# Loading each group of three weight units by two DMAs of 64 partitions, from two queues

## The chip, the cores and the metric

The kernel runs on all 8 cores of one Trainium2 chip, in one launch. Each core computes its own part and none sends anything to another. The metric is the device time of the slowest core, in microseconds (us).

## The reference

One transformer block on a sequence of 256 tokens with a model width of 2048, all in float32:

```python
xn = rms_norm(h, norm_mix_g)
proj = xn @ w_in                      # q, k, v of two mixers, and two gates
o_a = mixer_a(...)                    # windowed attention, 16 query heads, 2 key heads, with sinks
o_b = mixer_b(...)                    # chunked attention, 16 heads, relative bias
merged = sigmoid(g_a) * (o_a @ w_branch_a) + sigmoid(g_b) * (o_b @ w_branch_b)
h = h + merged @ w_out
hn = rms_norm(h, norm_ffn_g)
h = h + (silu(hn @ w_ffn_gate) * (hn @ w_ffn_up)) @ w_ffn_down      # inner width 5632
```

## The kernel before

Each core takes one chunk of 64 tokens and one half of the 2048 output columns, and streams nearly all of the weights from device memory. The stream is cut on the host into 208 units of 128 partitions x 2048 elements (1 MB each), laid out in the order of use: the projection first, then the branch matrices, w_out, gate and up, and down.

A unit goes through three engines, in steps numbered like the units. ScalarE (ACT) copies it into a rounded high part (`split_hi`, line 487, `w_hi`, three places, `HI_SLOTS`). VectorE (DVE) subtracts that from the unit and leaves the low part in place (`split_lo`, line 678, `w_lo` is the same memory as `raw`). TensorE (PE) multiplies with both parts (`multiply_own`, line 925 in most blocks) and then counts `unit_used` up by one. Each engine has its own instruction list, written out in the order of steps; semaphores are the only tie between engines. Beside the split, ACT's list holds the evictions, exponentials and copies of that step.

Arriving units lie in `raw`, nine places of one unit (`SLOTS`). Units 0 to 80 and 198 to 207 are loaded one at a time (line 404, the last three in pieces at line 407). Units 81 to 197 (`TRIPLES`) are loaded in 39 groups of three, each with one DMA (line 398): 128 partitions with 24 KB each, into three neighbouring places. All of these DMAs are issued by SyncE (SP), which does little else. Before the group at unit u, SP waits until `unit_used` reaches u - 6, that is until the three units that held these places have been multiplied:

```python
if u in TRIPLES:
    if u % 3 == 0:
        sp.wait_ge(unit_used, u - SLOTS + 3)
```

ACT waits for a unit's data in `split_hi`, after it has waited for a free place in `w_hi`, which is until `unit_used` reaches u - 2:

```python
if u >= HI_SLOTS:
    act.wait_ge(unit_used, u - HI_SLOTS + 1)
```

For a unit of a group the data's semaphore is `triple_landed` of its place (`unit_landed`, lines 311 to 313): a DMA adds 16 when it has landed, and a place is used again by every third group.

Of the kernel before, what the change touches and what calls it, by code (L numbers as in the profile page):

```python
# [13 lines left out]
P = 128  # L14
# [17 lines left out]
UNIT = UNIT_KT * COLS  # L32
SLOTS = 9
HI_SLOTS = 3
# [3 lines left out]
TRIPLES = range(81, 198)  # L38
# [107 lines left out]
def build(nc, xT, small, bias_in, w, w_triples, out):  # L146
# [12 lines left out]
    with ExitStack() as ctx:  # L159
# [7 lines left out]
        def at(name, shape, offset, dt=F32):  # L167
            return nc.alloc_sbuf_tensor_at(name, shape, dt, offset=offset)
# [4 lines left out]
        def sem(name):  # L173
            return ctx.enter_context(nc.semaphore(name))
# [3 lines left out]
        raw = at("raw", [P, SLOTS, UNIT], o_raw)  # L178
# [77 lines left out]
        triple_landed = [sem(f"triple_landed{i}") for i in range(SLOTS // 3)]  # L256
# [5 lines left out]
        hi_ready, lo_ready, unit_used = sem("hi_ready"), sem("lo_ready"), sem("unit_used")  # L262
# [23 lines left out]
        def groups(n):  # L286
            return slice(n * GROUP, (n + 1) * GROUP)
# [4 lines left out]
        def raw_unit(tile, u):  # L292
            return tile[:, u % SLOTS, :]

        def pieces(u):


            if u < NU - HALVED:
                return [(slice(0, UNIT), u)]
            number = u + (u - (NU - HALVED))  # L300
            count = 4 if u >= NU - QUARTERED else 2
            width = UNIT // count
            return [(slice(i * width, (i + 1) * width), number + i) for i in range(count)]

        def of_own(u):

            return u if u < TRIPLES[0] else u - len(TRIPLES)

        def unit_landed(u):

            if u in TRIPLES:
                place = u % SLOTS // 3
                return triple_landed[place], 16 * sum(v % SLOTS // 3 == place for v in range(TRIPLES[0], u + 1, 3))
            return landed[u % SLOTS], 16 * sum(v not in TRIPLES for v in range(u % SLOTS, u + 1, SLOTS))

        def two_pairs():

            return bank[VALUES][:, 0:2 * P].rearrange("p (j q) -> p j q", j=2)
# [49 lines left out]
        def rows_at(step, offset):  # L368

            found = [(r, b, t) for b in blocks for t, r in b.rows.items() if b.last + b.lag + t + offset == step]  # L370
            return [(b, t) for _, b, t in sorted(found, key=lambda x: x[0])]

        def own_at(step, offset):


            b = ending.get(step - offset)
            return b if b is not None and b.own is not None else None
# [3 lines left out]
        @block.sync  # L381
        def _(sp):

            for i in range(X_PARTS):
                sp.dma_start(x[:, i * X_KT:(i + 1) * X_KT, :].rearrange("p k s -> p (k s)"), xT[i]).then_inc(x_landed[i], 16)
                if i == 0:
                    sp.dma_start(consts[:, 0:IDENT], small[:, 0:IDENT]).then_inc(gains_landed, 16)
            sp.dma_start(ident, small[:, IDENT:SMALL]).then_inc(small_landed, 16)
            for u in range(NU):
                if u == BIAS_A_AT:  # L390
                    sp.dma_start(bias[:, 0:BIAS_B], bias_in[:, 0:BIAS_B]).then_inc(bias_a_landed, 16)
                if u == BIAS_B_AT:
                    sp.dma_start(bias[:, BIAS_B:], bias_in[:, BIAS_B:]).then_inc(bias_b_landed, 16)
                if u in TRIPLES:
                    if u % 3 == 0:
                        sp.wait_ge(unit_used, u - SLOTS + 3)
                        place = u % SLOTS
                        sp.dma_start(raw[:, place:place + 3, :].rearrange("p u c -> p (u c)"),
                                     w_triples[(u - TRIPLES[0]) // 3][:, 0:3 * UNIT]).then_inc(triple_landed[place // 3], 16)
                    continue  # L400
                if u >= SLOTS:
                    sp.wait_ge(unit_used, u - SLOTS + 1)
                if u < NU - HALVED:
                    sp.dma_start(raw_unit(raw, u), w[of_own(u)][:, 0:UNIT]).then_inc(landed[u % SLOTS], 16)
                    continue
                for cs, n in pieces(u):
                    sp.dma_start(raw_unit(raw, u)[:, cs], w[of_own(u)][:, cs]).then_inc(half_landed[n - (NU - HALVED)], 16)
            pieces_out = [groups(n) for n in range(OB - 1)]
            pieces_out += [slice(OT - GROUP, OT - 2), slice(OT - 2, OT)]
            for n, gs in enumerate(pieces_out):  # L410
                sp.wait_ge(out_ready, n + 1)
                sp.dma_start(out[:, gs, :], outT[:, gs, :]).then_inc(out_stored, 16)
            sp.wait_ge(out_stored, 16 * len(pieces_out))
# [55 lines left out]
        def _(act):  # L469
# [9 lines left out]
            def split_hi(u):  # L479
                if u >= HI_SLOTS:  # L480
                    act.wait_ge(unit_used, u - HI_SLOTS + 1)
                for cs, n in pieces(u):
                    if u < NU - HALVED:
                        act.wait_ge(*unit_landed(u))
                    else:
                        act.wait_ge(half_landed[n - (NU - HALVED)], 16)
                    A(w_hi[:, u % HI_SLOTS, cs], raw_unit(raw, u)[:, cs], ACT.Copy).then_inc(hi_ready, 1)  # L487

            def take_rows(b, t):

                r = b.rows[t]
                if r == 0:
                    act.wait_ge(x_rs_ready, 1)
                if r >= 2:
                    act.wait_ge(rows_turned, r - 1)
                if r >= 1:
                    act.wait_ge(row_ss_ready, r)
                if b.own is not None:
                    act.wait_ge(sums_turned, b.own + 1)
                    src = bank[b.turn_bank]  # L500
                    A(rows[:, r % 2, :], src[:], ACT.Copy)
                    A(rows_sq[:], src[:], ACT.Square).then_inc(rows_out, 1)
                    return
                act.wait_ge(unit_used, b.last + 1)
                width = b.cols // 2 if b.kind == "kv" else COLS
                src, rs = bank[row_banks(b)[t]], x_rs[:, 1 + t:2 + t]
                A(rows[:, r % 2, 0:width], src[:, 0:width], ACT.Copy, scale=rs)
                if b.kind == "kv":
                    v = src[:, width:2 * width].rearrange("p (h d) -> p h d", h=KVH)
                    A(v_a[:, :, 0, :], v, ACT.Copy, scale=rs)  # L510
                    A(v_a[:, :, 1, :], v, ACT.Copy, scale=rs)
                A(rows_sq[:, 0:width], src[:, 0:width], ACT.Square, scale=rs).then_inc(rows_out, 1)  # L512

            def take_v(b, t):
                act.wait_ge(unit_used, b.last + 1)
                A(v_b[:, t, b.n * COLS:(b.n + 1) * COLS], bank[row_banks(b)[t]][:], ACT.Copy,
                  scale=x_rs[:, 1 + t:2 + t]).then_inc(v_out, 1)
# [98 lines left out]
            for step in range(STEPS):  # L616
                if step < NU:
                    split_hi(step)
                for b, t in rows_at(step, ROW_TAKE):
                    take_rows(b, t)  # L620
                for t in range(2):
                    b = ending.get(step - ROW_TAKE - t)
                    if b is not None and b.kind == "vb":
                        take_v(b, t)
                for b, t in rows_at(step, ROW_KEEP):
                    take_turned_rows(b, t)
                b = own_at(step, NEXT_HI)
                if b is not None:
                    to_hi(b)
                b = own_at(step, READ_ACT)  # L630
                if b is not None:
                    take_turned(b)
                b = own_at(step, TAKE)
                if b is not None:
                    take_sums(b)
                if step - EXP in pair_at:
                    exp_scores(pair_at[step - EXP])
                if step - COPY_PROBS in pair_at:
                    copy_probT(pair_at[step - COPY_PROBS])
                if step - HEADS_HI in pair_at and pair_at[step - HEADS_HI] % 2:  # L640
                    heads_to_hi(pair_at[step - HEADS_HI])
                if step == last_gb.last + READ_ACT:
                    open_gates()
# [513 lines left out]
```

## Time and profile before

| | us |
|---|---|
| median of the timed runs (672.87 and 673.49) | 673.18 |
| the profiled execution | 671.34 |
| its span on the slowest core | 669.6 |
| PE busy | 575.6 (86%) |
| DVE busy | 527.7 (79%) |
| ACT busy | 474.8 (71%) |
| POOL busy | 43.5 (6%) |

The profiled execution's time is 1.74 us longer than its span; that lies around the instructions. A busy time is the sum over an engine's instructions, and engines overlap. The DMA's load isn't in the table: 222.57 MB were moved in the span, at a mean of 332 GB/s.

### The profile page before, as it was taken

How to read it: one execution, taken by the hardware profiler on the slowest of the kernel's cores; microseconds unless marked ns; L12 is line 12 of the kernel's file. 1: busy time of each engine (PE TensorE's matmuls, PEld its weight loads, DVE VectorE, ACT ScalarE, POOL GpSimd, SP SyncE). 2: the span in 40 equal slices, each digit the busy share in tenths (PEclk: the TensorE clock that was granted, in tenths of full speed). 3: DMA queues.
4: the chain of work that ended last, by engine and by line, in shares of the span. 5: the costliest groups of instructions: out<-in, count | busy, mean ns of one | idle time of the engine just before them, and what ended most of it. 6: DMA issues, size and time to landing. Idle time of an engine off the chain costs nothing.

```text
span 669.6 us, 6891 instructions; the slowest of 8 cores (667.1 to 669.6 us)
## 1 busy us (share of the span) xinstructions
PE 575.6 (86%) x2666; PEld 447.7 (67%) x2666; DVE 527.7 (79%) x406; ACT 474.8 (71%) x434; POOL 43.5 (6%) x38
## 2 busy tenths in 40 slices
PE   7999999999999979788787887778777878977796
PEld 7787877887877768566565565556555755754586
DVE  4877787888889969788886877777787777787796
ACT  6667766777799988666775856766677765677675
POOL 2503220124000000000010000000000000000000
PEclk9999999999999989889999988999998798799899
DMA  8999999999999999999999999999999999999994
GB/s 263 340 335 345 340 330 341 335 342 338 343 339 338 334 340 354 315 343 323 328 347 334 343 333 342 347 339 342 345 339 338 346 343 330 347 339 342 339 341 158
DMA packets 21056, 222.57 MB, mean 332 GB/s; under 512 B 2464, under 2 KB 2976, under 8 KB 4640
## 3 DMA queue, kind: packets, MB, share of 16 engines
q1 hardware_dynamic: 21024, 222.14, 97.8%
q8 instruction: 21, 0.34, 0.2%
q14 instruction: 11, 0.09, 0.0%
HBM read 221.86 MB, written 0.26 MB: 332 GB/s over the span
## 4 chain that ended last, share of the span: by engine, by line
DMA 36%; PE 17%; DVE 14%; ACT 8%; issue 4%; ACTq 0%
DMA raw<-w_triples 33%; DVE w_lo L678 12%; PE bank L925 11%; ACT w_hi L487 6%; DMA raw<-w 3%; PE bank L1036 2%; PE bank L927 1%; PE bank L957 1%; PE bank L963 1%; PE bank L958 1%; DVE prob L729 1%; PE bank L928 1%; DVE rows L719 0%; ACT prob L541 0%; DVE prob L741 0%
## 5 line engine op out<-in xcount | busy, mean ns | idle before, releaser
L678 DVE TENSOR_TENSOR w_lo<-raw,w_hi 128x2048 fp32r<-128x2048 f32 (+2 forms) x213 | 472.2, 2247 | 120.0 <-ACT w_hi L487 119.1
L487 ACT ACTIVATE w_hi<-raw 128x2048 fp32r<-128x2048 f32 (+2 forms) x213 | 392.5, 1868 | 143.0 <-DMA raw<-w_triples 106.1
L925 PE MATMUL bank<-w_lo,h_in 128*128 128x512 f32 x352 | 106.8, 427 | 28.1 <-DVE w_lo L678 27.3
L925 PE MATMUL bank<-w_hi,h_in 128*128 128x512 f32 x352 | 105.5, 424 | 15.5 <-ACT w_hi L487 15.4
L925 PEld LDWEIGHTS bank<-w_lo,h_in 128*128 128x128 f32 x352 | 66.8, 201 | 61.1 <-DVE w_lo L678 48.5
L925 PEld LDWEIGHTS bank<-w_hi,h_in 128*128 128x128 f32 x352 | 67.2, 201 | 36.0 <-ACT w_hi L487 18.3
L1036 PEld LDWEIGHTS bank<-two,sums 128*128 128x128 f32 x352 | 48.4, 204 | 23.4 <-ACT sums L574 11.9
L1036 PE MATMUL bank<-two,sums 128*128 128x64 f32 x352 | 48.6, 284 | 15.5 <-ACT sums L574 9.3
L925 PE MATMUL bank<-w_lo,xs 128*128 128x512 f32 x192 | 52.9, 397 | 2.7 <-DVE w_lo L678 2.6
L957 PE MATMUL bank<-w_hi,xs 128*128 128x512 f32 (+1 forms) x144 | 54.8, 384 | 0.0
L925 PE MATMUL bank<-w_hi,xs 128*128 128x512 f32 x192 | 54.7, 406 | 0.0
L958 PE MATMUL bank<-w_hi,xs 128*128 128x512 f32 (+1 forms) x144 | 53.8, 378 | 0.0
L925 PEld LDWEIGHTS bank<-w_lo,xs 128*128 128x128 f32 x192 | 35.1, 188 | 14.0 <-DVE w_lo L678 7.0
L925 PEld LDWEIGHTS bank<-w_hi,xs 128*128 128x128 f32 x192 | 34.1, 189 | 6.7 <-issue 0.5
L963 PE MATMUL bank<-w_lo,xs 128*128 128x512 f32 (+1 forms) x144 | 34.0, 378 | 0.3 <-DVE w_lo L678 0.2
L957 PEld LDWEIGHTS bank<-w_hi,xs 128*128 128x128 f32 x144 | 27.1, 188 | 5.5 <-ACT rows_sq L512 0.2
L958 PEld LDWEIGHTS bank<-w_hi,xs 128*128 128x128 f32 x144 | 27.1, 188 | 5.1 <-issue 0.2
L963 PEld LDWEIGHTS bank<-w_lo,xs 128*128 128x128 f32 x144 | 26.0, 188 | 5.7 <-DVE w_lo L678 0.7
L925 PE MATMUL bank<-w_lo,merged 128*128 128x512 f32 x64 | 18.4, 409 | 6.0 <-DVE w_lo L678 5.9
L925 PE MATMUL bank<-w_hi,heads 128*128 128x512 f32 x64 | 20.4, 444 | 1.2 <-ACT w_hi L487 1.2
L925 PE MATMUL bank<-w_lo,heads 128*128 128x512 f32 x64 | 19.0, 422 | 1.6 <-DVE w_lo L678 1.6
L925 PE MATMUL bank<-w_hi,merged 128*128 128x512 f32 x64 | 18.5, 411 | 1.7 <-ACT w_hi L487 1.7
(125 smaller groups left out, 476.2 us busy)
## 6 DMA issues: line engine op xcount, KB each, us to landing
raw<-w_triples SPq DMA_DIRECT2D x39, 3072.0 KB, 17.2
raw<-w SPq DMA_DIRECT2D x88, 1024.0 KB, 17.2
x<-xT SPq DMA_DIRECT2D x4, 512.0 KB, 6.8
raw<-w SPq DMA_DIRECT2D x4, 512.0 KB, 16.8
bias<-biases SPq DMA_DIRECT2D x1, 1024.0 KB, 17.8
raw<-w SPq DMA_DIRECT2D x4, 256.0 KB, 16.7
bias<-biases SPq DMA_DIRECT2D x1, 512.0 KB, 20.6
out<-outT SPq DMA_DIRECT2D x1, 128.0 KB, 16.6
```

The source lines that it names most:

```text
L487: A(w_hi[:, u % HI_SLOTS, cs], raw_unit(raw, u)[:, cs], ACT.Copy).then_inc(hi_ready, 1)
L678: V.tensor_tensor(raw_unit(w_lo, u)[:, cs], raw_unit(raw, u)[:, cs], w_hi[:, u % HI_SLOTS, cs].bitcast(F32), ALU.subtract).then_inc(lo_rea ...
L729: V.tensor_tensor_reduce(out=prob[:, i % 2, 0:keys], in0=bank[SCORES][:, 0:keys], in1=pair_bias(i), scale=1.0, scalar=start, op0=ALU.add, ...
L925: return M(bank[b.acc][:], operand(b, k), w, start=start, stop=stop)
L927: M(bank[b.acc][:, 0:half], operand(b, k), w[:, 0:half], start=start, stop=stop)
L928: return M(bank[END][:, half:COLS], operand(b, k), w[:, half:COLS], start=start, stop=stop)
L957: M(dst, xs[:, k, XHI + t * P:XHI + (t + 1) * P], hi[:, cs], start=k == 0, stop=False)
L958: M(dst, xs[:, k, XLO + t * P:XLO + (t + 1) * P], hi[:, cs], start=False, stop=False)
L963: ins = M(bank[at_bank][:, 0:b.cols], xs[:, k, XHI + t * P:XHI + (t + 1) * P], lo[:, cs], start=False, stop=k == KT - 1)
L1036: ins = M(bank[to][:, g * C:(g + 1) * C], sums[:, b.own % 2, g * P:(g + 1) * P], two[:, 0:C], start=True, stop=True)
```

## The change

The group's DMA is cut by partitions. SP issues the half of partitions 0 to 63 where it issued the whole. ACT issues the half of partitions 64 to 127 on its own queue (`load_half`), in its step u - 4, right behind that step's `split_hi`; it waits for the same value of `unit_used` as SP does. Both halves add 16 to the same semaphore, so its users wait for twice the value. The layout in device memory and in `raw` stays as it is.

```diff
--- before.py
+++ after.py
@@ -310,8 +310,14 @@
 
             if u in TRIPLES:
                 place = u % SLOTS // 3
-                return triple_landed[place], 16 * sum(v % SLOTS // 3 == place for v in range(TRIPLES[0], u + 1, 3))
+                return triple_landed[place], 2 * 16 * sum(v % SLOTS // 3 == place for v in range(TRIPLES[0], u + 1, 3))
             return landed[u % SLOTS], 16 * sum(v not in TRIPLES for v in range(u % SLOTS, u + 1, SLOTS))
+
+        def half_group(u, half):
+
+            ps, place = slice(half * P // 2, (half + 1) * P // 2), u % SLOTS
+            return (raw[ps, place:place + 3, :].rearrange("p u c -> p (u c)"),
+                    w_triples[(u - TRIPLES[0]) // 3][ps, 0:3 * UNIT])
 
         def two_pairs():
 
@@ -394,9 +400,8 @@
                 if u in TRIPLES:
                     if u % 3 == 0:
                         sp.wait_ge(unit_used, u - SLOTS + 3)
-                        place = u % SLOTS
-                        sp.dma_start(raw[:, place:place + 3, :].rearrange("p u c -> p (u c)"),
-                                     w_triples[(u - TRIPLES[0]) // 3][:, 0:3 * UNIT]).then_inc(triple_landed[place // 3], 16)
+                        dst, src = half_group(u, 0)
+                        sp.dma_start(dst, src).then_inc(triple_landed[u % SLOTS // 3], 16)
                     continue
                 if u >= SLOTS:
                     sp.wait_ge(unit_used, u - SLOTS + 1)
@@ -485,6 +490,12 @@
                     else:
                         act.wait_ge(half_landed[n - (NU - HALVED)], 16)
                     A(w_hi[:, u % HI_SLOTS, cs], raw_unit(raw, u)[:, cs], ACT.Copy).then_inc(hi_ready, 1)
+
+            def load_half(u):
+
+                act.wait_ge(unit_used, u - SLOTS + 3)
+                dst, src = half_group(u, 1)
+                act.dma_start(dst, src).then_inc(triple_landed[u % SLOTS // 3], 16)
 
             def take_rows(b, t):
 
@@ -616,6 +627,9 @@
             for step in range(STEPS):
                 if step < NU:
                     split_hi(step)
+                ahead = step + SLOTS - HI_SLOTS - 2
+                if ahead in TRIPLES and ahead % 3 == 0:
+                    load_half(ahead)
                 for b, t in rows_at(step, ROW_TAKE):
                     take_rows(b, t)
                 for t in range(2):
```

## Rows read from the trace of the kernel before

**Rows 1.** Spans of the cores (us from first to last instruction, mean granted clock).
```profile
core 0: 669.6 us, clock 0.964
...
core 4: 667.1 us, clock 0.924
```

**Rows 2.** The page, slices of the span: DMA busy share in tenths, and rate.
```profile
DMA  8999999999999999999999999999999999999994
GB/s 263 340 335 345 340 330 341 335 342 338 343 339 338 334 340 354 315 343 323 328 347 334 343 333 342 347 339 342 345 339 338 346 343 330 347 339 342 339 341 158
```

**Rows 3.** The page: DMA queues (packets, MB, share) and issues (KB, us to landing).
```profile
q1 hardware_dynamic: 21024, 222.14, 97.8%
...
## 6 DMA issues: line engine op xcount, KB each, us to landing
raw<-w_triples SPq DMA_DIRECT2D x39, 3072.0 KB, 17.2
```

**Rows 4.** Windows of core 0: one stretch of single units, one of groups.
```profile
core 0: us, PE busy (x) PEld busy (x) DVE busy (x) ACT busy (x) POOL busy (x), PEclk, DMA share, GB/s
30.00:262.00 232.00, 223.10 (x1044) 179.15 (x1043) 192.25 (x181) 179.85 (x203) 30.80 (x21) 0.99 1.00 339
285.00:625.00 340.00, 272.18 (x1138) 198.51 (x1136) 260.48 (x154) 230.64 (x171) 2.53 (x1) 0.95 1.00 339
```

**Rows 5.** Waits, 285 to 625 us: engine line, waited for, total us, times, longest.
```profile
engine line waited for: us in total, times, longest us
...
ACT w_hi L487 <- DMA raw<-w_triples: 98.0, 36, 4.3
DVE w_lo L678 <- ACT w_hi L487: 78.8, 37, 4.2
PEld bank L925 <- DVE w_lo L678: 62.9, 62, 1.6
PE bank L925 <- DVE w_lo L678: 35.7, 45, 1.1
```

**Rows 6.** Waits of SP's DMA queue, 285 to 625 us.
```profile
SPq L398 <- PE bank L925: 322.8, 36, 14.1
```

**Rows 7.** Line 398, the group's issue: duration in ns, and time to landing.
```profile
L398 SPq DMA_DIRECT2D raw<-w_triples x39: 327/328/328, 263.0 to 613.1; - x39
...
DMA to landing us min/median/max: 13.9/17.2/19.9
```

**Rows 8.** Windows: cores 0 and 1 at 370 us, then core 1 long.
```profile
370.00:375.00 5.00, 3.78 (x15) 2.16 (x13) 4.55 (x3) 5.00 (x6) 0.00 (x0) 1.00 1.03 405
...
core 1: us, PE busy (x) PEld busy (x) DVE busy (x) ACT busy (x) POOL busy (x), PEclk, DMA share, GB/s
370.00:375.00 5.00, 4.63 (x24) 3.46 (x22) 3.90 (x4) 3.60 (x4) 0.00 (x0) 1.00 0.81 270
...
285.00:625.00 340.00, 276.09 (x1133) 203.79 (x1132) 258.97 (x154) 229.40 (x170) 2.52 (x1) 0.93 1.00 338
```

**Rows 9.** The page, chain of waits by line.
```profile
DMA raw<-w_triples 33%; DVE w_lo L678 12%; PE bank L925 11%; ACT w_hi L487 6%; DMA raw<-w 3%; PE bank L1036 2%; PE bank L927 1%; PE bank L957 1%; PE bank L963 1%; PE bank L958 1%; DVE prob L729 1%; PE bank L928 1%; DVE rows L719 0%; ACT prob L541 0%; DVE prob L741 0%
```

**Rows 10.** Timeline of SP: first, third, last group issue (start us, us).
```profile
262.99 0.33 SPq L398 DMA_DIRECT2D raw<-w_triples  x1
...
277.90 0.33 SPq L398 DMA_DIRECT2D raw<-w_triples  x1
...
613.13 0.33 SPq L398 DMA_DIRECT2D raw<-w_triples  x1
```

**Rows 11.** Timeline of ACT around these issues (start us, us of the merged row).
```profile
262.35 5.51 ACT L487 ACTIVATE w_hi<-raw 128x2048 fp32r<-128x2048 f32 x3
...
281.75 3.70 ACT L487 ACTIVATE w_hi<-raw 128x2048 fp32r<-128x2048 f32 x2
...
614.82 3.70 ACT L487 ACTIVATE w_hi<-raw 128x2048 fp32r<-128x2048 f32 x2
```

**Rows 12.** DMA view of 285 to 625 us: packets, data queue, issues of groups.
```profile
DMA packets 5293, 115.41 MB, mean 339 GB/s; under 512 B 592, under 2 KB 592, under 8 KB 592
...
q1 hardware_dynamic: 5281, 115.24, 99.7%
...
raw<-w_triples SPq DMA_DIRECT2D x36, 3072.0 KB, 17.2
```

**Rows 13.** Windows of core 0 near the end.
```profile
640.00:645.00 5.00, 5.00 (x43) 5.00 (x44) 5.00 (x4) 4.18 (x3) 0.00 (x0) 1.00 0.98 349
645.00:650.00 5.00, 4.95 (x39) 4.54 (x38) 5.00 (x3) 3.58 (x3) 0.00 (x0) 1.00 0.99 350
```

## The prediction

> **What bounds the kernel now.** I read the spans of the cores first, to see whether one core or one die sets the time. None does: the eight cores end within 2.5 us [rows 1]. Then the slices of the page: the DMA engines are 90% busy or more from the second slice to the last but one, and the rate stays near 340 GB/s whichever matrix is streamed [rows 2]. The page's times of the DMA issues give what the change touches: 39 groups of 3072 KB, that is 39 x 3072 x 1024 = 122.7 MB of the 222.14 MB that the data queue moves, each landing 17.2 us after its issue (median) [rows 3].
>
> The windows then answer what limits the DMA. Between 30 and 262 us, where units come one at a time, and between 285 and 625 us, where they come in groups, the rate is the same 339 GB/s with a DMA share of 1.00 [rows 4]. So three times the bytes per DMA bought no rate, and what a DMA costs to start or end isn't the limit. In the second stretch the engines have room: PE is busy 272 of 340 us, DVE 260, ACT 231. What they wait for is seen in the waits: ACT stands 98.0 us waiting for groups to land, in 36 waits, which is once per group; DVE then waits for ACT, and PE for both [rows 5]. SP waits 322.8 us for buffers [rows 6], but at 17.2 us from issue to landing, against 122.7 MB / 339 GB/s / 39 = 9.28 us for the bytes of one group, a group spends 17.2 - 9.28 = 7.9 us behind bytes already queued, and 13.9 - 9.28 = 4.6 us at the least [rows 3, 7]. That queue is the cover for anything the change does to the moment of issue.
>
> Is it this core's engines that give only 339? One moment says no. Between 370 and 375 us core 0 moved 405 GB/s while core 1 moved 270, its DMA share down to 0.81. Their sum is 675; in the long stretch it is 339 + 338 = 677 [rows 4, 8]. One core takes what its neighbour leaves. The pair shares a supply of about 677 GB/s, and core 0's own engines and queue can do at least 405; they could lose 16% of that pace (339 / 405 = 0.84) before it told. I take the bound to be that shared supply: 122.7 MB at 339 GB/s is 361.9 us of the span, and it stays 361.9 us unless the change alters the supply or takes away more than those 16%. The chain of waits agrees as far as it goes: landings of groups are its largest item, 33% [rows 9].
>
> **The change part by part.** *The SP half.* The same 39 issues on SP, each of 64 partitions, at the same moments. SP's issue takes 0.328 us [rows 7]. Nothing is saved, as SP waits for buffers almost all the time.
>
> *The ACT half.* 39 more issues, now on the engine that splits the weights. No issue by ACT stands in this trace. The nearest row is SP's 0.328 us, so the cost is 39 x 0.328 = 12.8 us of ACT if it is as on SP, and nothing at the lower end. They lie in the stretch where ACT has 98.0 us of waiting [rows 5]. I take nothing for the path; 12.8 us is the price without that cover.
>
> *The wait in front of it.* load_half(u) runs in step u - 4, right behind split_hi(u - 4). It waits for unit_used to reach u - 6, and split_hi(u - 4) has just waited for u - 4 - 3 + 1 = u - 6. It is the same count, so the wait has ended already and holds up nothing. Behind it on ACT stand this step's evictions and the next w_hi, for which DVE and then PE wait; they move back by the issue alone.
>
> *How late the ACT half is.* SP issues as soon as the count is there; ACT must first do what is queued in front and then the w_hi of unit u - 4. Counting the w_hi rows gives, for the first group, SP at 262.99 and the w_hi of unit 77 (second of three in its row) ending at 262.35 + 2/3 x 5.51 = 266.0: 3.0 us late. For the third group it is 277.90 and 281.75 + 3.70 = 285.45: 7.5 us. For the last it is 613.13 and 614.82 + 3.70 = 618.5: 5.4 us [rows 10, 11]. So the mean of these three is 5.3 us. If the two queues share the engines, the SP half alone is 9.28 / 2 = 4.6 us of work, which comes on top of the 7.9 us queued in front: the engines would run dry at a lateness over 12.5 us, or 9.2 us where the queue is at its shortest. None of the three comes near. I take 0. The other end, without any cover: a place is refilled 39 / 3 = 13 times, one turn after the other, so 13 x 5.3 = 69 us.
>
> *More and smaller DMAs.* 39 more, each with 16 small completion packets (592 packets under 512 B for the 37 DMAs of the long stretch [rows 12]). The rows of data stay as long as they were: 115.41 MB in 5293 - 592 = 4701 packets is 24.5 KB each, one partition's share of a group, which a split by partitions doesn't cut. The bound on the cost is the comparison above: single units have three times the DMAs per byte, at the same 339 GB/s. So 0.
>
> *The two partition halves.* This is what the trace doesn't show: no DMA in it covers 64 partitions, and no second data queue runs. At the one end it changes nothing, since the supply is shared. At the other, the two halves collide: if the 16 engines, working on one half, reach only half of the paths into SBUF, the pace of core 0 is half of the 405 shown, 203 GB/s; then 122.7 / 0.203 = 604 us instead of 361.9, or +242 us. Here a rule of the Trainium skill speaks against the change: "SBUF — State Buffer", sections "Door 1: The DMA port swizzle" and "Can I just issue two DMAs to hit both halves?", says that partitions 0 to 63 reach only 8 of the 16 ports (196 GB/s at 1 MiB against 328 for all 128) and that two DMAs on the two halves at once came out only 6% above one. By that page the stretch would go at about 1.06 x 196 = 208 GB/s, an estimate of 590 us or +228 us. No run here shows it.
>
> I choose the end without a collision. The nearest rows are those of this core working 16% below what it can do, so the engines would have to collide often before the shared supply stopped being the limit, and the halves don't start together (3.0 to 7.5 us apart).
>
> *Sum.* 0 (SP) + 0 (ACT's issues, in its waits) + 0 (lateness, in the queue) + 0 (more DMAs) + 0 (halves) on the profiled execution's 671.34 us. The two timed runs of before have a median of 673.18, 1.8 above the profiled one, and the forecast for a median is likewise 673 us.
>
> **The rivals.** *Collision of the halves (slower).* Both queues fill from the same event, so all engines may work on the same half at the same time. For it: both halves are queued in the same order behind each other. Against it: the ACT half comes 3 to 7.5 us later, so the engines can get out of step. With full collision: +242 us, 673 + 242 = 915 us. If an engine collides for half of its work, a row takes 1.5 times as long, 405 / 1.5 = 270 GB/s, 454 us, +92 us, 765 us. It decides from the point where the pace falls below 339, that is from a loss of 16% of 405; 2% of the whole (13.5 us) is reached at 122.7 / (361.9 + 13.5) = 327 GB/s.
>
> *Late ACT half (slower).* If each queue has engines or a share of its own, the queue in front of the ACT half is short, and its lateness comes on the path: between 0 and 69 us, so up to 742 us. For it: lateness of 7.5 us against a shortest queue of 4.6. Against it: 7.9 us is the usual queue, and 98 us of waits are spread over all groups.
>
> *A better rate (faster).* Two queues could keep more in flight. The best 5 us at the end, where core 0 isn't fed by its neighbour's stall, are 349 and 350 GB/s [rows 13]: 122.7 / 0.350 = 350.6, or -11.3 us, 662 us. Against it: 1 MB and 3 MB DMAs have one rate, and a pair's sum doesn't move. More than 2% would need 122.7 / (361.9 - 13.5) = 352 GB/s on all cores.
>
> **How the numbers follow.** No change 0.50; collision 0.36; late ACT half 0.08; better rate 0.06, of which I put 0.05 beyond 2%. About 2% is what a measurement of this kernel can tell from no change. So faster 0.05, within 2% 0.51, slower 0.44. The likeliest case is no change, 673 us, with its own range of 662 to 686 (the better rate below, the 12.8 us of ACT's issues above). The other sign has so much weight that the range goes on into it: from 662 to 860 us, which leaves out about 0.03 below and, of the collision, the third nearest to full, 0.13.
>
> **What would show it.** Right: 339 GB/s and a DMA share of 1.00 between 285 and 625 us, SP's and ACT's issues landing within about 17 us, ACT waiting for DMA as long as before less the 12.8 us. Wrong by collision: the same DMA share of 1.00 at 200 to 300 GB/s, and landing times far over 17.2 us on both queues, with ACT's waits for landings grown by the loss. Wrong by lateness: a DMA share under 1.00 in the group stretch, and ACT's halves the ones that land last. Wrong by a better rate: over 345 GB/s on both cores of a pair.

## The result: 841 us, a quarter slower, with the DMA engines as busy as before

| | before | after |
|---|---|---|
| median, us | 672.41 (671.17 to 691.48) | 841.16 (829.84 to 866.62) |
| ratio | | 1.2427 (95% interval 1.238 to 1.2474) |
| span of the profiled execution, us | 669.6 | 838.7 |

The ratio here, and every ratio below, leaves out executions that ran slow beside the others of their kernel (here 5 of 11 after and 1 of 10 before; of experiment 6 it keeps two of four); without them the medians are 835.4 and 672.3 us, 163 us apart.

The predicted 673 us with no change missed; the rival that the prediction priced at 765 to 915 us, a collision of the halves, holds the measured time. The page of the changed kernel, its slices, DMA queues (packets, MB, share of 16 engines) and issues:

```profile
DMA  8999999999999999999999999999999999999992
GB/s 272 337 340 336 340 340 340 343 336 340 343 338 306 215 224 223 237 225 232 236 214 236 227 237 231 227 239 240 243 246 231 243 243 243 236 233 241 223 384 98
...
q1 hardware_dynamic: 18528, 160.79, 66.4%
q10 hardware_dynamic: 3120, 61.34, 31.3%
...
raw<-w_triples SPq DMA_DIRECT2D x39, 1536.0 KB, 19.3
raw<-w_triples ACTq DMA_DIRECT2D x39, 1536.0 KB, 26.1
```

The slices answer to [rows 2]. Up to the twelfth the rate is the one of before; then, with the first group, it falls to 214 to 246 GB/s, and it comes back to 384 for a moment when the groups are through. The DMA digits stay at 9 all along: the engines aren't idle, they are slow. Two data queues are there now, and the bytes are those of [rows 3]. A half of 1536 KB takes 19.3 us (SP) and 26.1 us (ACT) to land, where the whole of 3072 KB took 17.2. (Both halves add to one semaphore, so the page can't tell their signals apart: 26.1 us, counted from ACT's issue, is when the last of the group's 32 signals was in; 19.3, from SP's, is when half of them were.) The windows of the slowest core, with the same columns as [rows 4]:

```profile
core 4: us, PE busy (x) PEld busy (x) DVE busy (x) ACT busy (x) POOL busy (x), PEclk, DMA share, GB/s
30.00:262.00 232.00, 223.20 (x1051) 179.00 (x1050) 192.87 (x181) 180.56 (x204) 31.27 (x21) 0.99 0.99 339
285.00:770.00 485.00, 333.51 (x1112) 253.01 (x1112) 258.25 (x154) 228.64 (x171) 2.53 (x1) 0.75 1.00 234
```

With single units 339 GB/s as before; with groups 234, at DMA shares of 0.99 and 1.00. That is nearly the whole loss: 122.7 MB at 234 GB/s is 524 us against 361.9, or 162 of the 163 us. The waits between 300 and 770 us show who pays, as in [rows 5]:

```profile
engine line waited for: us in total, times, longest us
ACT w_hi L492 <- DMA raw<-w_triples: 235.1, 35, 8.7
...
DVE w_lo L692 <- ACT w_hi L492: 221.1, 36, 7.7
```

ACT waits 235.1 us for landings in these 470 us where it waited 98.0 in 340, still once per group, and DVE waits for ACT. Over all groups it waits 263.5 us for landings, where it was 106.1: the growth of 157 us is nearly all of the loss. The granted clock of TensorE in the stretch of groups fell from 0.95 to 0.75, a mix of its two levels (1.2 and 2.4 GHz), with PE busy 69% of the stretch instead of 80%. That isn't the cause, as experiment 4 shows the same loss of pace with no matmul at all. In the chain by line, [rows 9] had 33% for these landings:

```profile
DMA raw<-w_triples 64%; DVE w_lo L692 4%; ACT w_hi L492 3%; PE bank L939 3%; PE bank L941 1%; PE bank L942 1%; PE bank L1050 0%; PE bank L971 0%; PE bank L977 0%; PE bank L972 0%; DVE prob L743 0%; DVE rows L733 0%; DVE prob L755 0%; ACT prob L552 0%; DVE heads L763 0%
```

### The profile page after: what moved, and what is told of

Its sections match the earlier page's. It is cut to its first block, busy times and chain, and to the rows that moved or that the text cites. A ratio compares the mean times of both kernels' runs of the same rounds, so it can differ in the third digit from the quotient of the medians.

```text
span 838.7 us, 6930 instructions; the slowest of 8 cores (814.2 to 838.7 us)
## 1 busy us (share of the span) xinstructions
PE 648.3 (77%) x2666; PEld 508.8 (61%) x2666; DVE 527.8 (63%) x406; ACT 474.7 (57%) x434; POOL 41.2 (5%) x38
## 4 chain that ended last, share of the span: by engine, by line
DMA 64%; PE 8%; DVE 6%; ACT 4%; issue 2%; ACTq 0%
DMA raw<-w_triples 64%; DVE w_lo L692 4%; ACT w_hi L492 3%; PE bank L939 3%; PE bank L941 1%; PE bank L942 1%; PE bank L1050 0%; PE bank L971 0%; PE bank L977 0%; PE bank L972 0%; DVE prob L743 0%; DVE rows L733 0%; DVE prob L755 0%; ACT prob L552 0%; DVE heads L763 0%
## 5 line engine op out<-in xcount | busy, mean ns | idle before, releaser
L492 ACT ACTIVATE w_hi<-raw 128x2048 fp32r<-128x2048 f32 (+2 forms) x213 | 392.3, 1867 | 312.4 <-DMA raw<-w_triples 263.5
L939 PE MATMUL bank<-w_hi,h_in 128*128 128x512 f32 x352 | 134.0, 516 | 69.3 <-ACT w_hi L492 69.3
L939 PEld LDWEIGHTS bank<-w_hi,h_in 128*128 128x128 f32 x352 | 86.3, 258 | 96.0 <-ACT w_hi L492 52.8
L939 PE MATMUL bank<-w_lo,h_in 128*128 128x512 f32 x352 | 126.0, 491 | 12.6 <-DVE w_lo L692 12.6
L939 PEld LDWEIGHTS bank<-w_lo,h_in 128*128 128x128 f32 x352 | 83.5, 245 | 45.4 <-DVE w_lo L692 26.5
L1050 PE MATMUL bank<-two,sums 128*128 128x64 f32 x352 | 60.9, 332 | 57.2 <-ACT sums L585 35.6
L1050 PEld LDWEIGHTS bank<-two,sums 128*128 128x128 f32 x352 | 60.7, 250 | 66.6 <-ACT sums L585 38.6
L939 PE MATMUL bank<-w_hi,merged 128*128 128x512 f32 x64 | 24.3, 515 | 11.7 <-ACT w_hi L492 11.7
L939 PE MATMUL bank<-w_hi,hidden 128*128 128x512 f32 x44 | 16.1, 498 | 18.2 <-ACT w_hi L492 18.2
L977 PEld LDWEIGHTS bank<-w_lo,xs 128*128 128x128 f32 x144 | 26.1, 188 | 5.7 <-DVE w_lo L692 0.7
L939 PEld LDWEIGHTS bank<-w_hi,merged 128*128 128x128 f32 x64 | 15.4, 254 | 16.2 <-ACT w_hi L492 9.7
L939 PE MATMUL bank<-w_lo,merged 128*128 128x512 f32 x64 | 22.4, 482 | 2.7 <-DVE w_lo L692 2.7
## 6 DMA issues: line engine op xcount, KB each, us to landing
raw<-w_triples SPq DMA_DIRECT2D x39, 1536.0 KB, 19.3
raw<-w_triples ACTq DMA_DIRECT2D x39, 1536.0 KB, 26.1
raw<-w SPq DMA_DIRECT2D x4, 512.0 KB, 10.9
```

The lines of the kernel that those rows point to most:

```text
L939: return M(bank[b.acc][:], operand(b, k), w, start=start, stop=stop)
L977: ins = M(bank[at_bank][:, 0:b.cols], xs[:, k, XHI + t * P:XHI + (t + 1) * P], lo[:, cs], start=False, stop=k == KT - 1)
L1050: ins = M(bank[to][:, g * C:(g + 1) * C], sums[:, b.own % 2, g * P:(g + 1) * P], two[:, 0:C], start=True, stop=True)
```

## The experiments

Three theories were told apart first. P: a DMA on partitions 0 to 63, or 64 to 127, reaches half of the paths into SBUF, whatever queue it is on. Q: two queues disturb each other on the engines. L: ACT's issue is too late or costs ACT too much. In a second round P was split in two: S (a DMA must span both halves of SBUF) and E (engines that take partitions in order must not meet on a path). Each run has its own runs of the kernel before beside it on its chip: 679.44 us for the first four, 672.44 for the next four, 668.99 for the last three.

**1. Both halves from SP, on one queue.**

```diff
-                        dst, src = half_group(u, 0)
-                        sp.dma_start(dst, src).then_inc(triple_landed[u % SLOTS // 3], 16)
+                        for half in range(2):
+                            dst, src = half_group(u, half)
+                            sp.dma_start(dst, src).then_inc(triple_landed[u % SLOTS // 3], 16)
...
-                if ahead in TRIPLES and ahead % 3 == 0:
+                if False:
                     load_half(ahead)
```

> Both halves of each group are issued by SP, one behind the other on its one queue; ACT issues nothing. Theory P (a DMA on partitions 0 to 63 or 64 to 127 reaches only half of the paths into SBUF, whichever queue it is on): the stretch of groups stays slow, 200 to 245 GB/s, since on one queue the halves still follow each other; 830 to 920 us. Theory Q (two queues on the same 16 engines disturb each other): there is one queue again, 339 GB/s, about 673 us. Theory L (ACT issues too late, or the issue costs ACT too much): ACT issues nothing, about 673 us.

A single run: 889.84 us against 679.44. The window with groups (columns here and below as in [rows 4]):

```profile
285.00:625.00 340.00, 220.14 (x718) 167.36 (x719) 165.15 (x102) 147.30 (x111) 2.53 (x1) 0.69 1.01 213
```

213 GB/s without a second queue and without a half from ACT. Q and L fall as the cause. With the second queue, in the changed kernel, it was 234, so that queue costs no pace here.

**2. Two queues, halves by columns.**

```diff
-            ps, place = slice(half * P // 2, (half + 1) * P // 2), u % SLOTS
-            return (raw[ps, place:place + 3, :].rearrange("p u c -> p (u c)"),
-                    w_triples[(u - TRIPLES[0]) // 3][ps, 0:3 * UNIT])
+            cs, place = slice(half * 3 * UNIT // 2, (half + 1) * 3 * UNIT // 2), u % SLOTS
+            return (raw[:, place:place + 3, :].rearrange("p u c -> p (u c)")[:, cs],
+                    w_triples[(u - TRIPLES[0]) // 3][:, cs])
```

> As the changed kernel, SP and ACT issue half a group each at the same moments, but a half is now all 128 partitions with the first or the last 12 KB of each. Theory P: every DMA reaches all paths, 339 GB/s, 670 to 680 us. Theory Q: two queues as before, 230 to 245 GB/s, about 841 us. Theory L: the same late half on ACT, about 841 us.

683.56 us against 679.44, a ratio of 1.007 (1.0046 to 1.0094). Single units and groups, windows:

```profile
30.00:262.00 232.00, 222.84 (x1061) 179.22 (x1060) 194.84 (x181) 183.31 (x205) 28.28 (x22) 1.00 1.00 335
285.00:625.00 340.00, 268.30 (x1109) 194.47 (x1109) 254.91 (x151) 224.84 (x167) 2.53 (x1) 0.94 1.00 333
```

Two queues, the same moments, the same bytes per DMA: 333 GB/s, beside 335 for single units on this chip. P stands. A loss of 0.7% is left that P doesn't explain.

**3. The whole group from ACT.**

```diff
-            ps, place = slice(half * P // 2, (half + 1) * P // 2), u % SLOTS
+            ps, place = slice(0, P), u % SLOTS
...
-                        dst, src = half_group(u, 0)
-                        sp.dma_start(dst, src).then_inc(triple_landed[u % SLOTS // 3], 16)
+                        pass
```

(The factor of 2 in `unit_landed` goes as well.)

> The whole group in one DMA of 128 partitions, issued by ACT alone, at the place in its list where the changed kernel issues its half; SP issues only the single units. Theory P: 339 GB/s, 670 to 680 us. Theory Q: one queue at a time in the stretch of groups, also 670 to 680 us. Theory L: now all bytes are late, by 3 to 7.5 us per group against a queue of 4.6 to 7.9 us; clearly slower than 673, up to 841 us and more.

685.63 us, a ratio of 1.0098 (1.0061 to 1.0135). The window:

```profile
285.00:625.00 340.00, 274.52 (x1117) 201.50 (x1117) 259.24 (x155) 227.90 (x170) 2.52 (x1) 0.92 1.00 335
```

335 GB/s. All issues of groups on ACT cost 1.0%, far from what L asked for. They weren't late, though, as the expectation took them to be: in this trace ACT issues a group 0.03 us (median; 0.7 in the mean, 9.9 at most) after the count of `unit_used` that lets it go. So the run tests issuing from ACT; lateness is tested in experiment 10.

**4. The pace of a DMA by its partitions, without the computation.** The kernel leaves out the computation; SP and ACT only issue these loads. The stages are told in the expectation:

```python
[("sp", all_, whole)], [("sp", low, whole)], [("sp", mid, whole)],
[("sp", low, whole), ("sp", high, whole)], [("sp", low, whole), ("act", high, whole)],
[("sp", mid, whole), ("act", slice(0, 32), whole), ("act", slice(96, 128), whole)],
[("sp", all_, left), ("act", all_, right)], [("sp", slice(0, 32), whole)],
```

> Leaves out the whole computation: only loads of groups into the nine places, three groups in flight, in eight stages of 15 groups: (1) 128 partitions from SP; (2) partitions 0 to 63 from SP; (3) partitions 32 to 95 from SP; (4) 0 to 63, then 64 to 127, both from SP; (5) 0 to 63 from SP, 64 to 127 from ACT; (6) 32 to 95 from SP, 0 to 31 and 96 to 127 from ACT; (7) 128 partitions, half of the columns from SP and half from ACT; (8) partitions 0 to 31 from SP. Theory P, in GB/s: 339, at most 203, 339, about 203, 203 to 245, over 245, 339, at most 203. Theory Q: 339, 339, 339, 339, 240, 240, 240, 339. Theory L: 339 in all, as nothing here is late.

Windows inside the eight stages, the last number is GB/s:

```profile
core 6: us, DVE busy (x) POOL busy (x), PEclk, DMA share, GB/s
10.00:135.00 125.00, 0.00 (x0) 0.00 (x0) 1.00 1.00 333
155.00:255.00 100.00, 0.00 (x0) 0.00 (x0) 1.00 1.00 205
270.00:330.00 60.00, 0.00 (x0) 0.00 (x0) 1.00 1.00 331
345.00:555.00 210.00, 0.00 (x0) 0.00 (x0) 1.00 1.01 210
575.00:770.00 195.00, 0.00 (x0) 0.00 (x0) 1.00 1.01 222
790.00:990.00 200.00, 0.00 (x0) 0.00 (x0) 1.00 1.01 216
1010.00:1135.00 125.00, 0.00 (x0) 0.00 (x0) 1.00 1.00 338
1150.00:1200.00 50.00, 0.00 (x0) 0.00 (x0) 1.00 1.01 205
```

Partitions 0 to 63 alone go at 205 GB/s, and so do 0 to 31 alone. The middle 64, on the same queue with the same lines, go at 331, as all 128 do (333). So neither the number of partitions nor the size of the DMA makes it slow, but which partitions they are. Two halves from one queue give 210, from two queues 222: the loss is there within one DMA, before another queue has any part in it. The DMA share is 1.00 or 1.01 throughout. The sixth stage shows that a fast DMA beside two slow ones doesn't save them (216, where theory P had asked for over 245).

The same trace answers a question of the prediction, whether this core's engines could do more than 339 GB/s. Near the end core 4 is still in the seventh stage, with all 128 partitions, while its neighbour, core 5, is in the eighth. The same window of core 4, then of core 5 (time from each core's first instruction):

```profile
1105.00:1120.00 15.00, 0.00 (x0) 0.00 (x0) 1.00 1.01 428
...
1105.00:1120.00 15.00, 0.00 (x0) 0.00 (x0) 1.00 0.96 195
```

Core 4 goes at 428 beside a neighbour at 195; between 1020 and 1080 us, when both were in the seventh stage, it was 340 beside 338. So 339 is not the limit of a core's own engines: it is a core's share of something that the pair has in common.

**5 and 9. Two queues, even and odd partitions.** One line differs from the changed kernel:

```diff
-            ps, place = slice(half * P // 2, (half + 1) * P // 2), u % SLOTS
+            ps, place = slice(half, P, 2), u % SLOTS
```

> As the changed kernel, but SP loads the even and ACT the odd partitions of a group, 64 each. Theory S (what counts is that a DMA's partitions span both halves of SBUF, as partitions 32 to 95 do in the run on pace, stage 3): both DMAs span them, 339 GB/s, 670 to 690 us. Theory E (the 16 engines take a DMA's partitions in order, 4 in a row for 64 partitions, and the pace falls when two engines are on one path at a time; 0 to 3 and 32 to 35 lie on one path, and so on): engine 0 has partitions 0, 2, 4, 6 and engine 4 has 32, 34, 36, 38, on the same two paths; the pace falls as with halves, 200 to 250 GB/s, 820 to 890 us.

> The kernel of the run on even and odd partitions again, now timed in rounds: it keeps everything of the changed kernel (two queues, ACT's late issue, 64 partitions per DMA) but the choice of partitions. If the choice is all of the loss, the time is that of the kernel before within 0.5%; if the late issue or the second queue costs something of its own, as the run on columns hinted, it is 0.5 to 1% slower.

The first, a single run, gave 672.7 us beside 672.44 for the kernel before; in rounds it was 672.37 beside 668.99, a ratio of 1.0041 (1.0026 to 1.0056). The window of the second run:

```profile
285.00:625.00 340.00, 275.34 (x1135) 202.94 (x1133) 259.80 (x153) 229.60 (x170) 2.53 (x1) 0.93 0.99 338
```

and its issues of groups, on the page:

```profile
raw<-w_triples SPq DMA_DIRECT2D x39, 1536.0 KB, 13.9
raw<-w_triples ACTq DMA_DIRECT2D x39, 1536.0 KB, 16.7
```

This is the changed kernel in all but the choice of partitions, and 24% of loss become 0.4%. The last signal of a group is now in after 16.7 us. E, which asked for 820 us and more, falls.

**6. Whole groups in turn from SP and ACT.**

```diff
-                    if u % 3 == 0:
+                    if u % 6 == 3:
                         sp.wait_ge(unit_used, u - SLOTS + 3)
...
-                if ahead in TRIPLES and ahead % 3 == 0:
+                if ahead in TRIPLES and ahead % 6 == 0:
```

(With whole groups, as in 3.)

> Whole groups of 128 partitions, in turn one from SP and one from ACT, each 3072 KB; ACT issues where the changed kernel issues its half. Theory P: 339 GB/s as far as this chip gives it, within 1% of the kernel before. Theory Q (two queues disturb each other): over 3% slower. What a late issue on ACT costs (0.7 to 1.0% in the runs on columns and on whole groups from ACT) should come out between 0 and 1%, as only every second group is late.

699.2 and 700.5 us, 4% over 672.44. I had expected 1% at most; over 3% is what Q was to give. The window with groups:

```profile
285.00:640.00 355.00, 285.91 (x1092) 222.54 (x1092) 251.15 (x149) 225.42 (x168) 2.53 (x1) 0.79 0.94 313
```

and its waits in this stretch:

```profile
ACT w_hi L492 <- DMA raw<-w_triples: 114.7, 25, 11.1
```

The DMA share is 0.94: here the engines do run dry. ACT waits in 25 places instead of 36, the longest 11.1 us where it was 4.3. Lateness isn't it: ACT issues a group 0.75 us (median, 4.5 at most) after the count that lets it go. What the trace shows is that the groups land unevenly: one lands 2.8 to 19.0 us after the one before it, where it was 7.4 to 10.9 us in the kernel before. This fits two neighbouring groups that move side by side on two queues, so that the earlier lands later than it would alone; no run tests it by itself. So Q can't be put aside for whole groups in turn; but the changed kernel's loss is there without a second queue (experiment 1).

**7. Halves by columns, both from SP.** Experiment 2 with the loop over both halves of experiment 1.

> Half the columns of all 128 partitions in each DMA, as in the run on columns, but both halves issued by SP, one behind the other. If the 0.7% of the run on columns came from ACT's late issue or from the second queue, this one has the time of the kernel before, within 0.3%; if it came from lines of 12 KB instead of 24 KB or from the second DMA, it stays 0.7% slower.

673.36 us against 672.44, a ratio of 1.0012 (1.0 to 1.0023); the window:

```profile
285.00:625.00 340.00, 277.10 (x1134) 204.69 (x1134) 260.94 (x154) 230.36 (x171) 2.53 (x1) 0.92 0.99 338
```

The second DMA and the shorter lines cost 0.1%. What was lost in experiment 2 came from the second queue or from ACT's issuing on it; which of them isn't shown.

**8. More choices of partitions.** As experiment 4, without the computation, with other stages (shortened here):

```python
all_, high, slice(16, 80), slice(0, 128, 2),        # each from SP alone
("sp", slice(0, 128, 2)) with ("act", slice(1, 128, 2)),
("sp", low) with ("act", high), in turn with ("sp", high) with ("act", low),
slice(0, 16)                                        # from SP alone
```

> Leaves out the whole computation, as the run on pace: seven stages of 15 groups: (1) 128 partitions from SP; (2) partitions 64 to 127 from SP; (3) 16 to 79 from SP; (4) the even partitions of 128 from SP; (5) the even partitions from SP and the odd ones from ACT; (6) as the changed kernel, but SP and ACT exchange halves in every second group; (7) partitions 0 to 15 from SP. Theory S (a DMA that spans both halves is fast), in GB/s: 335, 205, 335 or the share of paths that 16 to 79 reach (12 of 16, about 250), 335, 335, 205 to 245, at most 205. Theory E (two engines on one path at a time): 335, 205, 205 to 250 (the slower engines set the landing), 205 to 250, 205 to 250, 205 to 245, about 102.

The windows of its stages, with the columns of experiment 4:

```profile
10.00:135.00 125.00, 0.00 (x0) 0.00 (x0) 1.00 1.00 337
155.00:255.00 100.00, 0.00 (x0) 0.00 (x0) 1.00 1.01 208
272.00:372.00 100.00, 0.00 (x0) 0.00 (x0) 1.00 1.00 209
390.00:445.00 55.00, 0.00 (x0) 0.00 (x0) 1.00 1.00 332
465.00:585.00 120.00, 0.00 (x0) 0.00 (x0) 1.00 1.00 340
605.00:805.00 200.00, 0.00 (x0) 0.00 (x0) 1.00 1.01 212
828.00:870.00 42.00, 0.00 (x0) 0.00 (x0) 1.00 1.04 112
```

64 to 127 go like 0 to 63 (208), and 0 to 15 at half of that (112). The even partitions go at 332 on one queue, and even and odd on two queues at 340. But 16 to 79 go at 209, though they span both halves: S falls too, and so does its other form, by which they were to have 250, a pace by the share of paths that they reach. Exchanging the halves between the queues in every second group helps nothing (212).

**10. ACT's even-odd half issued two steps later.**

```diff
-                ahead = step + SLOTS - HI_SLOTS - 2
+                ahead = step + SLOTS - HI_SLOTS - 4
```

> Even and odd partitions, with ACT's issue two steps later, behind the w_hi of unit u - 2: 2 x 3.07 us more, about 11.4 us late in the mean. If bytes queued in front cover it as the prediction reckoned (dry only beyond 9.2 to 12.5 us), it is under 2% slower. If the late half's own way back counts (a place has 3 x 9.2 = 27.6 us for a turn, of which splitting and multiplying three units take some 10 us, so that 11.4 us of lateness leave 6 us for a landing that takes 4.6 us or more), it is over 2% slower, with a DMA share under 1.00 in the stretch of groups.

729.09 us, a ratio of 1.0897 (1.0868 to 1.0927). In its trace ACT's half is issued 10.3 us after SP's in the mean (5.0 to 15.5), in experiment 9's 0.7. The window:

```profile
285.00:625.00 340.00, 264.50 (x988) 200.11 (x988) 226.38 (x136) 199.99 (x149) 2.53 (x1) 0.83 0.81 292
```

The DMA share is 0.81: the queue does run dry, at a mean lateness that lies between the 9.2 and the 12.5 us at which the prediction put the edge.

**11. Uneven and sparse choices, and copies inside SBUF.**

As experiment 4, without the computation, all from SP, with these partitions (shortened here), the last two copied from another tile in SBUF:

```python
all_, slice(24, 88), slice(48, 112), slice(48, 80), slice(0, 128, 4), all_, low
```

> Leaves out the whole computation: seven stages of 15 loads on SP, three in flight: (1) 128 partitions from device memory; (2) partitions 24 to 87; (3) 48 to 111; (4) 48 to 79; (5) every fourth partition, 32 in all; (6) 128 partitions copied from SBUF to SBUF; (7) partitions 0 to 63 copied from SBUF to SBUF. If the shared memory is what limits a DMA of 128 partitions, stage 6, which doesn't touch it, goes clearly over 339 GB/s; if the core's own engines limit it, 339 or less. If a DMA needs as many partitions below 64 as above it, stages 2 and 3 go at 205 to 250 and stages 4 and 5 at 335; if what counts is how many paths its partitions reach, stages 2 to 5 lie between 205 and 335 and stage 4 at about 205. Stage 7: half of stage 6 or less.

```profile
20.00:140.00 120.00, 0.00 (x0) 0.00 (x0) 1.00 1.00 339
160.00:262.00 102.00, 0.00 (x0) 0.00 (x0) 1.00 1.01 200
280.00:380.00 100.00, 0.00 (x0) 0.00 (x0) 1.00 1.00 204
395.00:445.00 50.00, 0.00 (x0) 0.00 (x0) 1.00 1.01 204
452.00:484.00 32.00, 0.00 (x0) 0.00 (x0) 1.00 0.99 334
500.00:645.00 145.00, 0.00 (x0) 0.00 (x0) 1.00 1.00 293
665.00:770.00 105.00, 0.00 (x0) 0.00 (x0) 1.00 1.00 195
```

24 to 87 and 48 to 111 go at 200 and 204, and so do 48 to 79 (204), which have as many partitions below 64 as above, so that balance isn't what counts either. Every fourth partition, 32 in all, goes at 334, where 0 to 31 went at 205. The copy inside SBUF (293) reads and writes there and stays under 339; it doesn't tell whether what the pair of cores shares is the device memory, and that stays open. The low half of it goes at 195, two thirds of 293 rather than the half or less that was expected. In every load above, the rows in device memory had the numbers of the partitions, so a load alone can't tell which side makes a choice slow. The copy of the low half touches no device memory and is about as slow as its load (195 and 205 GB/s), which speaks for SBUF as the side that limits.

Taken together: full pace for 0 to 127, 32 to 95, every second and every fourth; half for 0 to 63, 64 to 127, 0 to 31, 48 to 79, 16 to 79, 24 to 87 and 48 to 111; a third for 0 to 15 (112). The Trainium skill, "SBUF — State Buffer", section "Door 1: The DMA port swizzle", puts partitions p and p + 32 on one of 16 ports and p + 64 on another, four neighbours to a port. By this map of the Trainium skill each choice with full pace loads all 16 ports alike, and every other one leaves some out or loads some twice as much as others; 48 to 79 reach 8 ports, 0 to 15 reach 4. The traces agree in all twelve choices. By the same map 24 to 87 reach 14 ports and go no faster than 0 to 63, which reach 8 (200 and 205): so the pace fits the load of the fullest port, and not the number of ports reached. The same page of the Trainium skill, section "Can I just issue two DMAs to hit both halves?", has two DMAs on the two halves only 6% above one; the trace agrees: here 222 against 205 is 8%.

## Why the prediction was wrong

*What bounds the kernel.* The reading of before held: 339 GB/s with groups as with single units, and what ended the waits was the landing. That the limit is a supply shared by the pair of cores was argued from 405 + 270 GB/s [rows 8]; experiment 4 bears it out, with 428 GB/s on a core whose neighbour is slow.

*The step that failed* is "The two partition halves", where the end without a collision was taken, at 0, for two reasons. The first was that the core works 16% below what it can do. The collision took more: from 405 to 234 is 42%, and a half by itself is at 205 (experiment 4). The second was that the halves don't start together. They were 2.6 us apart (median) in the changed kernel, but that looked for the collision between the two DMAs, and it is inside each. Experiment 1 has it on one queue, and experiment 4 with one half alone. What starts when is of no use when a half by itself goes at 205.

*The upper bound was well sized.* Half of the 405 GB/s in [rows 8] was 203, and the half alone was measured at 205 to 208. With both halves in flight on two queues it was 222 when they started together (within 0.3 us, experiment 4), and 234 to 244 in the changed kernel, by core. So the price of +242 us came down to +163. The page of the Trainium skill that spoke against the change gave +228 us by 208 GB/s; it had the sign and, by two fifths too much, the size.

*ACT's issues and the wait in front of them* at 0: nearly right. Everything of the change but the choice of partitions costs 0.4% (experiment 9), 2.7 us of 669, and a whole group from ACT 1.0%. An issue takes longer than was reckoned, as the changed kernel's instructions on these lines show (ns min/median/max):

```profile
L404 SPq DMA_DIRECT2D raw<-w_triples x39: 465/466/547, 262.5 to 774.4; - x39
...
L498 ACTq DMA_DIRECT2D raw<-w_triples x39: 472/473/567, 262.5 to 775.7; - x39
```

That comes with the shape of the DMA and not with the engine: half a group of 64 partitions takes 466 ns on SP and 473 on ACT, a whole group 328 on SP [rows 7] and 334 on ACT (experiment 3). The sum is 39 x 0.473 = 18.4 us where 12.8 were reckoned. But all of it runs beside ACT's own instructions and holds up none of them visibly, as the first group of experiment 9 shows (start us, us):

```profile
262.75 1.91 ACT L492 ACTIVATE w_hi<-raw 128x2048 fp32r<-128x2048 f32 x1
263.40 0.60 ACTq L498 DMA_DIRECT2D raw<-w_triples  x1
```

*How late the ACT half is* at 0: the zero held (experiment 9), but not for the reason given. The prediction let the issue start at the end of a w_hi, 3.0 to 7.5 us late. In these rows it starts in the middle of a w_hi, 0.02 us after SP's issue of the same group (263.38 us). Over the 39 groups of experiment 9 it is 0.01 us late in the median and 0.7 in the mean, so the cover was hardly needed. How far it reaches isn't shown: somewhere up to a mean lateness of 10.3 us, at which the queue ran dry and 60 us, 9.0%, were lost (experiment 10).

*More and smaller DMAs* at 0: right within 0.1% (experiment 7).

*The rivals.* The collision decided, with its sign in the profile as written: a DMA share of 1.00 at 200 to 300 GB/s and longer landings on both queues. Its chance of 0.36 was too low beside 0.50 for no change: the Trainium skill's measured rate stood against an absence of rows, and the absence was read as evidence. The range of 662 to 860 us held the time only because the rival's weight was carried into it, not because the forecast had the mechanism.

## What to carry to other kernels

A DMA's pace depends on which partitions it touches: where a stream is limited by its DMAs, split a transfer by columns, or by every second partition, and not into 0 to 63 and 64 to 127, on one queue or on two. Where DMA engines are all busy and the rate has fallen, look at the shapes of the transfers, not at their moments. A second queue for data that already stream at the full rate brought nothing in any of these runs, and whole groups in turn on two queues cost 4%. An issuer that is also a computing engine must issue well ahead of the moment at which the queue runs dry; read from the trace when its issues start, as they need not wait for the end of the instruction in front of them.

## What was not expected

Partitions 32 to 95 load as fast as all 128 (331 against 333 GB/s), as theory P had it, but 16 to 79 and 24 to 87, as many and only shifted, go at 209 and 200. And 32 partitions, every fourth, go at 334, faster than 64 neighbours at 205. A share of DMA engines of 1.00 says nothing of their pace: it stood beside 428 GB/s and, with 1.04, beside 112.
